# Four whole column tiles instead of six in the two feed-forward up maps of a two-block float32 kernel

## The edit

WHOLE goes from 6 to 4 in the class that both up maps share, so one more pair of tiles in each goes through the seven products (19 to 20 pairs, 13 to 14 pairs). With it the third portion of activation sums goes from behind `("in", 2, 512)` to behind `("in", 1, 512)`, and the fourth from behind `("in", 4, 512)` to behind `("in", 3, 512)`. A third map that uses the same scheme keeps WHOLE = 6.

```diff
     def terms(self, what, m, a):
-        return {("in", 3, 0): 0, ("in", 0, 512): 1, ("in", 2, 512): 2, ("in", 4, 512): 3}.get((what, m, a))
+        return {("in", 3, 0): 0, ("in", 0, 512): 1, ("in", self.WHOLE // 2 - 1, 512): 2, ("in", self.WHOLE - 1 if self.WHOLE == 4 else 4, 512): 3}.get((what, m, a))
...
     PARTS = ("a11", "a12", "a22", "s1", "s2", "s3", "s4", "a21")
+    WHOLE = 4
     AT = {"p1": ("s3",), "p2": ("s1",), "p3": ("s2", "s4")}
```

## What the kernel has to compute

```python
def swiglu(h, w_gate, w_up, w_down):                 # first block, hidden width 2816
    return (jax.nn.silu(h @ w_gate) * (h @ w_up)) @ w_down

h2 = modulate(rms_norm(x, g_pre_ffn[l]), sh_f, sc_f)
x = x + gt_f * rms_norm(swiglu(h2, w_gate[l], w_up[l], w_down[l]), g_post_ffn[l])
...
hf = rms_norm_2(x, pre_ffn_g[l])                     # second block, hidden width 4096
u = jnp.square(jax.nn.relu(hf @ w_up[l])) @ w_down[l]
x = x + rms_norm_2(u, post_ffn_g[l])
```

## Baseline

| what | value |
|---|---|
| median time | 3052.82 us |
| profiled execution: its own time | 3052.03 us |
| profiled execution: span of the profile | 3050.3 us |
| TensorE (PE) busy | 2938.4 us, 96% |
| VectorE (DVE) busy | 1974.5 us, 65% |
| ScalarE (ACT) busy | 1462.9 us, 48% |
| mean granted TensorE clock | 0.991 |
| all waits of PE in the first up map (660 to 1140 us) | 0.8 us |
| all waits of PE in the second up map (2385 to 2760 us) | 5.4 us |

### One profiled run, no edit

One profiled execution on the slowest core, in us unless ns is written; L12 is line 12 of the kernel. 1 busy time (PEld: TensorE's weight loads), 2 busy tenths in 40 slices (PEclk: granted clock), 3 DMA queues, 4 the chain that ended last, 5 costly groups with the idle time before them and its releaser, 6 DMA issues. The chain is left out here.

```text
span 3050.3 us, 46806 instructions
## 1 busy us (share of the span) xinstructions
PE 2938.4 (96%) x18638; PEld 2340.8 (77%) x18638; DVE 1974.5 (65%) x3424; ACT 1462.9 (48%) x2678; POOL 0.2 (0%) x4
## 2 busy tenths in 40 slices
PE   8999999999999999999999989889899999999998
PEld 4676666688888888888888878777778887778886
DVE  4755766658666657877555476777655676656775
ACT  5324555645333334564334377566533555454443
POOL 0000000000000000000000000000000000000000
PEclk9999999999999999999999999999999999999999
DMA  7530000052333347553333342000054334456654
GB/s 277 198 127 1 1 1 1 15 166 73 90 104 104 104 136 272 179 176 104 111 111 110 124 131 58 30 24 24 3 171 167 125 104 145 148 189 241 239 187 148
DMA packets 257018, 359.75 MB, mean 118 GB/s; under 512 B 12832, under 2 KB 142496, under 8 KB 253600
## 3 DMA queue, kind: packets, MB, share of 16 engines
q1 hardware_dynamic: 256800, 356.76, 35.2%
HBM read 272.29 MB, written 84.41 MB: 117 GB/s over the span
## 5 line engine op out<-in xcount | busy, mean ns | idle before, releaser
L206 PE MATMUL ps<-ffn_h,wh 128*128 128x512 f32 x2176 | 671.7, 390 | 6.3 <-DVE ob L1372 5.4
L443 DVE TENSOR_TENSOR wl<-wr,wh 128x512 fp32r<-128x512 f32 x610 | 402.3, 686 | 300.0 <-ACT wh L419 297.6
L419 ACT ACTIVATE wh<-wr 128x512 fp32r<-128x512 f32 x610 | 360.4, 624 | 454.7 <-PE ps L206 345.1
L206 PEld LDWEIGHTS ps<-ffn_h,wh 128*128 128x128 f32 x2176 | 407.4, 188 | 95.3 <-DVE ob L1372 9.6
L206 PE MATMUL ps<-ffn_h,wl 128*128 128x512 f32 x1088 | 423.4, 389 | 0.0
L206 PE MATMUL ps<-in_h,wh 128*128 128x512 f32 x1200 | 369.9, 389 | 2.1 <-DVE ob L1372 2.1
L206 PE MATMUL ps<-wh,wh 128*128 128x512 f32 x756 | 294.8, 390 | 3.3 <-DVE wl L443 3.1
L206 PE MATMUL ps<-wh,wl 128*128 128x512 f32 x756 | 294.2, 389 | 0.0
L206 PE MATMUL ps<-wl,wh 128*128 128x512 f32 x756 | 294.1, 389 | 0.0
L206 PEld LDWEIGHTS ps<-in_h,wh 128*128 128x128 f32 x1200 | 225.0, 188 | 49.4 <-DVE ob L1372 2.5
L206 PEld LDWEIGHTS ps<-ffn_h,wl 128*128 128x128 f32 x1088 | 204.3, 188 | 42.5
(11 more groups left out here) (407 smaller groups left out, 5258.0 us busy)
## 6 DMA issues: line engine op xcount, KB each, us to landing
hid<-ob SPq DMA_DIRECT2D x174, 256.0 KB, 2.3
wr<-hid SPq DMA_DIRECT2D x84, 512.0 KB, 4.8
wr<-in_w_down SPq DMA_DIRECT2D x72, 512.0 KB, 4.3
wr<-in_w_up SPq DMA_DIRECT2D x54, 512.0 KB, 4.4
wr<-in_w_in SPq DMA_DIRECT2D x42, 512.0 KB, 4.8
kept<-ob SPq DMA_DIRECT2D x84, 256.0 KB, 2.0
late<-in_w_ada SPq DMA_DIRECT2D x16, 1024.0 KB, 5.9
wr<-in_w_out SPq DMA_DIRECT2D x32, 512.0 KB, 4.4
```

Of the source, the lines that this page charges most:

```text
L206: return e.op.matmul(out, left, right, start=start, stop=stop, skip_group_check=True)
L419: e.op.activation(self.rows(s)[0], src, ACT.Copy).then_inc(*e.event(self.name + "_act", ("w_high", self.name, s)))
L443: e.op.tensor_tensor(lo, src, hi.bitcast(F32), ALU.subtract).then_inc(*e.event(self.name + "_dve", ("w_low", self.name, s), *done))
```

## Forecast, written ahead of the run

The prediction took TensorE to bound both up maps. Matmuls saved, stalls and restarts summed as -5.4 + 18.8 + 4.6 = +18 us, giving 3070 us, range 3056 to 3077, with a 0.80 chance of slower by over 0.2%.

## On the chip

Run time went up by 0.70%.

With four whole tiles the kernel takes 3073.94 us (median of 4 runs, 3070.62 to 3080.20), against 3052.85 us for the kernel before (4 runs): a ratio of 1.0070, 95% interval 1.0053 to 1.0088. The profiled execution of the kernel after took 3070.62 us, with a span of 3068.8 us and a mean granted clock of 0.989 (a share of full speed: 1.00 is 2.4 GHz, 0.50 is 1.2 GHz). The kernel is 24 matmuls shorter and 0.7% slower.

The account below looks back on a forecast made before the run.

Parts of the forecast that it names:

- 24 matmuls off the path: Both up maps on TensorE: 12 matmuls fewer in each at 0.226 us, taking 5.4 us off the path.
- Stall in the first map: First up map: TensorE wants p1's copy for p2 at 747.3, ScalarE makes it near 757.7; a stall of some 10.3 us.
- Stall in the second map: Second up map: same order without the multiplications, a stall estimated at 8.5 us.
- Restart at the lower clock after each stall: TensorE behind the stalls of both up maps: slower matmuls on restarting, 2.3 us more each by estimate.
- The strongest way to the other side: Start of the products: ScalarE and VectorE have more room, no stall, 24 matmuls come off whole; 3047.4 us; no separate chance.
- the 4.13 us that the forecast had gone by: Idle time in the earlier trace after which matmuls took 0.63 us each until past 88.25, against 0.39 elsewhere.

## Review

### Why the prediction was right

The forecast was 3070 us (3056 to 3077), slower; measured were 3073.94 us. The main cause is the one it named: in each up map TensorE stands still between the second and the third product, 10.1 us in the first map and 9.0 us in the second, waiting for ScalarE to copy the first product out of its bank. ScalarE takes its work in order, and the copy stands behind the rounding of the fourth portion of activation sums, which VectorE makes late, since the four whole groups that gave it time are gone. With the copies of the first two products alone moved ahead of those roundings on ScalarE, and VectorE's program untouched, the waits fell to 2.6 and 3.2 us and the kernel to 3064.62 us, 1.0038 times the time before in place of 1.0070. The Trainium skill, page "Perfetto Trace Analysis", section "Tensor Engine Instruction (MATMUL, LD_WEIGHTS)", says that ScalarE and VectorE work through their queues strictly in order; the trace agrees: p1 was finished by about 740.7 us (p5, 2.7 us long, ended near 743.4), and its copy ran at 752.95, right after six roundings that stand before it in the program.

Point by point:

- 24 matmuls off the path, 5.4 us. Right: 18614 matmuls where there were 18638, and the sums of the measured parts below come near the map lengths only with that saving in them.
- Stall in the first map, 10.3 us by adding up VectorE's operations, at 0.65 us each, up to the fourth portion. Measured 10.1 us, and by the steps forecast: VectorE was to begin the portion 3.9 us after TensorE was through with the first two products (751.2 against 747.3) and began it 4.0 us after.
- Stall in the second map, estimated at 8.5 us from the first, without a sum of its own. Measured 9.0 us.
- Restart at the lower clock after each stall, 2.3 us by estimate. Right in kind, a little too large: with the granted clock at 0.50 at first, eleven matmuls lost 1.9 us. It is no fixed price: after the shorter waits (4.6 and 4.2 us) with the fourth portion put behind the second product, it was 2.9 us.
- Not in the sum: waits of the last product, p4, for VectorE's sum out of p7's bank in the second map, which rose from 5.4 us in 10 waits to 8.5 us in 11. They were 8.5, 9.3 and 11.0 us in the three kernels with four tiles in that map and 4.8 to 6.1 us in the three with six, so they go with the number of whole tiles; one more pair explains one wait. The longest grew from 0.8 to 1.7 us. The sum that p4 waits for stands in VectorE's program behind another one, which waits for a store of the hidden activations to land. But for the last one in the map, each p4 wait was VectorE's wait for that store less 2.65 to 2.67 us: 1.66 after 4.31 us, 0.42 after 3.08 us, and before the change 0.62 after 3.28 us. Why some of the stores landed later is open.

With the measured sizes (wait for the copy, p4's rise, restart, matmuls saved) the sum is, for the first map, 10.1 + 1.9 - 2.7 = 9.3 us against 9.4 measured, and for the second 9.0 + 3.1 + 1.9 - 2.7 = 11.3 against 11.9. The forecast's +18 us was short of the measured 21.1 mainly by the 3.1 us of p4, which it did not have.

The strongest way to the other side, room enough on ScalarE and VectorE for no stall to arise (3047.4 us), goes by the averages: VectorE is busy for 65% of the kernel. In the kernel after it was busy for 8.67 of the 9.00 us from 744 to 753. That the stall hangs on this backlog, and not on the portion standing next to the products, is shown by six tiles with the portion moved to that same place: waits of only 1.3 and 1.2 us, 3057.35 us. There VectorE began the portion 4.8 us before TensorE was through with the first two products, after the change 4.0 us behind that moment; the 8.8 us between them are what the waits of 10.1 and 1.3 us differ by.

What remains open: after either of the two repairs tried, the fourth portion put behind the second product (3063.74 us) or the copies put ahead of it on ScalarE (3064.62 us), the kernel with four tiles is still 0.4% slower than with six. The rows show what is left (waits for the copy of 4.6 and 4.2 us or 2.6 and 3.2 us, restarts, longer p4 waits); no run took all of it away, so that four tiles could win their 5.4 us is not shown.

### What to carry to other kernels

Work that costs the bottleneck engine more may still pay, if it covers work of the other engines that the next stage needs: before removing it, add up what those engines do in that stretch, operation by operation, and see what the next stage waits for. On an engine that works in order, look at what stands ahead of a copy that frees or hands on a bank, and not only at how long the copy takes. And add the restart to a stall: here each of the two cost about 1.9 us more than its wait, and in another order, with waits half as long, 2.9 us.

### What the runs showed of the hardware

TensorE's clock was lower also after idle times shorter than the 4.13 us that the forecast had gone by. With the copies of the first two products moved ahead on ScalarE, the wait in the first map was only 2.63 us, and the matmuls behind it started at a granted clock of 0.50 (750.9 to 753.5 us); in the second map, after 3.18 us, they first ran at full speed (1.00 from 2466.0 to 2467.1 us) and then at 0.50 (2467.2 to 2470.0 us). TensorE's timeline of that kernel:

```profile
750.86 1.22 PE L206 MATMUL ps<-ffn_h,wh 128*128 128x512 f32 x2 [2.63 <-ACT u L1257]
751.88 0.63 PE L206 MATMUL ps<-ffn_h,wl 128*128 128x512 f32 x1
...
2466.11 0.73 PE L206 MATMUL ps<-ffn_h,wh 128*128 128x512 f32 x2 [3.18 <-ACT u L1257]
2466.68 0.39 PE L206 MATMUL ps<-ffn_h,wl 128*128 128x512 f32 x1
...
2467.50 0.63 PE L206 MATMUL ps<-ffn_h,wl 128*128 128x512 f32 x1
```

After idle times of 1.33 and 1.15 us (six tiles, the portion moved) the granted clock stayed at 1.00, and so it did after 1.75 and 2.48 us in the kernel with the copies moved. Of two idle times so near each other, 2.48 and 2.63 us, one was followed by the lower clock and the other was not; what else decides is not shown by these runs.

At the lower clock three matmuls took 1.28 us from start to start (the `wl` matmuls at 754.60 and 755.88 us of the kernel after), 0.427 us each. The Trainium skill, page "TensorE: Matmul & The Clock Gate", section "Wait — 56ns, not 53.3ns?", gives 426.7 ns from start to start for 512 columns at 1.2 GHz, and the trace agrees; at 2.4 GHz it gives 215.7 ns, where these float32 parts showed 0.226 us, so here the measurement stands.
